# Half of the local attention's projections laid into its own steps, and the prompt's head-norm squares moved to ScalarE, in a four-layer flow-matching mixer

### What is the reference?

```python
def mixer_layer(x, shift, scale, gate, norm_g, w_in, lam, lam_init, diff_g, sink, w_f, w_out,
                rope_a=None, rope_b=None, ctx=None):
    h = rms_norm(x, norm_g) * (1.0 + scale) + shift
    proj = h @ w_in
    qa, ka, va, qbq, kbk, vbv, uc, z = jnp.split(proj, split_points(), axis=-1)
    ...
    if ctx is None:                      # prompt, 256 tokens
        oa = diff_attention(qa, ka, va, lam)
        ob = sink_attention(qbq, kbk, vbv, sink)
    else:                                # sample, 2048 tokens and 256 of context
        oa = diff_attention(apply_rope(qa, cos_a, sin_a), k_all, v_all, lam)
        ob = banded_sink_attention(apply_rope(qbq, cos_b, sin_b), apply_rope(kbk, cos_b, sin_b),
                                   vbv, kc_b, vc_b, sink)
    oa = (rms_norm(oa, diff_g) * (1.0 - lam_init)).reshape(b, s, A_WIDTH)
    oc = fourier_mix(uc, w_f)
    mix = jnp.concatenate([oa, ob, oc], axis=-1) * jax.nn.silu(z)
    return x + gate * (mix @ w_out), new_ctx
```

### What does the change do?

In the sample layers, the dense stretch ahead of the window steps keeps the q, k, v units of blocks 0 and 1 and the context keys; those of blocks 2 and 3 become `late_units`, cut into parts and laid into the window steps ahead of head 0's units. A new `place_window` spreads these parts by their size, not by their number. The first window step of each block waits for the rotated queries and keys that it needs, where before one wait at the first step covered all. The weight load for the modulation is issued behind the first half of the window's masks. In heads 1 to 3 the context key unit stands four steps later.

In the prompt, head 0's first key, value and query units move from steps 1 and 2 to the front of block 1; the other units shift accordingly, the output projection of block 0 is spread 4, 2, 2 (before 3, 2, 3), and the next layer's norm units start in step 21, three a step (before four each in steps 20 and 21). The squares of the head norm are summed by ScalarE, behind its division, where VectorE did it one step later; the square of the other half of the residual comes behind the division. VectorE's normalisation of a head stands ahead of the step's units.

```diff
--- before.py
+++ after.py
@@ -230,20 +230,26 @@
 
         u = []
         late = []
-        for b in range(self.nblk):
-            for a in (("q", 4, b), ("q", 5, b), ("k", 4, b)):
-                u.append(a)
-                u.extend(late)
-                late = [(a[0] + "r", a[1], a[2])]
+        for a in (("q", 4, 0), ("q", 5, 0), ("k", 4, 0), ("q", 4, 1), ("q", 5, 1), ("k", 4, 1)):
+            u.append(a)
+            u.extend(late)
+            late = [(a[0] + "r", a[1], a[2])]
         u.append(("v", 4, 0))
         u.extend(late)
-        u.extend(("v", 4, b) for b in range(1, self.nblk))
-        u.append(("ck", 4, 0))
+        u += [("v", 4, 1), ("ck", 4, 0)]
         return u
 
+    def late_units(self):
+
+        u = [("k", 4, 2), ("v", 4, 2), ("kr", 4, 2)]
+        u += [("q", 4, 2), ("q", 5, 2), ("qr", 4, 2), ("k", 4, 3), ("qr", 5, 2), ("v", 4, 3), ("kr", 4, 3)]
+        u += [("q", 4, 3), ("q", 5, 3), ("qr", 4, 3)]
+        return u
+
     def front_units(self, b):
 
-        return [("kv", 4, 2 * b), ("kv", 4, 2 * b + 1), ("q", 4, b), ("q", 5, b), ("kt", 4, b)]
+        first = [("kv", 0, 0), ("kv", 0, 1), ("q", 0, 0), ("kt", 0, 0)] if b else []
+        return [("kv", 4, 2 * b), ("kv", 4, 2 * b + 1), ("q", 4, b), ("q", 5, b), ("kt", 4, b)] + first
 
     def head_units(self, h):
         u = []
@@ -296,8 +302,7 @@
         turns, tail = [], []
         for s in self.steps:
             if s.last:
-                pieces = (((0, "ratio"), (2, "join"), (5, "square")) if self.sample else ((1, "square"),)) if s.h < 4 else (
-                    (0, "sink"),)
+                pieces = (((0, "ratio"), (2, "join"), (5, "square")) if self.sample else ()) if s.h < 4 else ((0, "sink"),)
                 for n, piece in pieces:
                     at = s.i + n
                     if at < len(self.steps):
@@ -326,6 +331,9 @@
 
             slots = [s for s in self.steps[first:first + count] for _ in range(2 if s.last and self.sample else 1)]
             parts = [(u,) + p for u in units for p in self.parts_of(u)]
+            if self.sample:
+                place_window(parts, slots, end)
+                return
             mine = [t for t in turns if t[0] < end and t not in done]
             due = 0.0
             for n, s in enumerate(slots):
@@ -349,6 +357,32 @@
                 done.append(t)
                 put(self.steps[max(t[0], slots[-1].i)], (t[1], 0, 1, 1))
 
+        def size(part):
+            whole = {"q": 16, "k": 16, "v": 16, "mod": 8}.get(part[0][0], 1)
+            return whole * (part[2] - part[1]) / part[3]
+
+        def place_window(parts, slots, end):
+
+
+            mine = [t for t in turns if t[0] < end]
+            due = 0.0
+            for n, s in enumerate(slots):
+                due += (sum(size(p) for p in parts) - due) / (len(slots) - n)
+                if mine and s.i >= mine[0][0] and (not parts or parts[0][1] == 0):
+                    done.append(mine[0])
+                    put(s, (mine.pop(0)[1], 0, 1, 1))
+                    due -= 2
+                ended = 0
+                while parts and due >= size(parts[0]) / 2 and ended < 2:
+                    ended += parts[0][2] == parts[0][3]
+                    due -= size(parts[0])
+                    put(s, parts.pop(0))
+            for part in parts:
+                put(slots[-1], part)
+            for t in mine:
+                done.append(t)
+                put(self.steps[max(t[0], slots[-1].i)], (t[1], 0, 1, 1))
+
         def place_head(h, base):
 
 
@@ -358,7 +392,7 @@
                 parts = [(u,) + p for u in units for p in ([(0, 1, 1)] if b == 0 and u[0] == "v" else self.parts_of(u))]
                 for place, part in zip(places, parts):
                     at.setdefault(base + 18 * b + place, []).append(part)
-            at.setdefault(base + 18 + 10, []).append((("ck", h, 0), 0, 1, 1))
+            at.setdefault(base + 18 + 14, []).append((("ck", h, 0), 0, 1, 1))
             return at
 
         def place_mods(units, base):
@@ -367,7 +401,8 @@
         done = []
         mods = [("mod", n, 0) for n in self.mods]
         if self.sample:
-            place(self.head_units(0) + mods[0:1], 0, nw - 3, nw - 3)
+            head = self.head_units(0)
+            place(self.late_units() + head[0:1] + [("qr", 5, 3)] + head[1:] + mods[0:1], 0, nw - 3, nw - 3)
             at = {}
             for h in range(1, 4):
                 at.update(place_head(h, nw + (h - 1) * nd))
@@ -395,23 +430,26 @@
     def prompt_units(self):
 
         out = [[] for _ in self.steps]
-        for n, (h, b) in enumerate([(0, 0), (1, 0), (2, 0), (3, 0), (0, 1), (1, 1), (2, 1)]):
-            out[2 * n + 1] += [("kv", h, 2 * b), ("kv", h, 2 * b + 1)]
-            out[2 * n + 2] += [("q", h, b), ("kt", h, b)]
+        for at, h, b in ((1, 1, 0), (3, 2, 0), (5, 3, 0), (7, 0, 1), (9, 1, 1), (12, 2, 1)):
+            out[at] += [("kv", h, 2 * b), ("kv", h, 2 * b + 1)]
+            out[at + 1] += [("q", h, b), ("kt", h, b)]
         out[15] += [("kv", 3, 2), ("kv", 3, 3)]
         for d in range(8):
-            out[16 + (d > 2) + (d > 4)].append(("out", d, 0))
-        out[18] += [("sq", 0, 0)]
-        out[19] += [("q", 3, 1), ("sq", 1, 0)]
-        out[20] += [("kt", 3, 1), ("ss", 0, 0)] + [("nm", k, 0) for k in range(4)]
-        out[21] += [("nm", k, 0) for k in range(4, 8)]
+            out[16 + (d > 3) + (d > 5)].append(("out", d, 0))
+        out[17] += [("sq", 0, 0)]
+        out[19] += [("kt", 3, 1), ("q", 3, 1), ("sq", 1, 0)]
+        out[20] += [("ss", 0, 0)]
+        for k in range(8):
+            out[21 + k // 3].append(("nm", k, 0))
         return out
 
     def parts_of(self, u):
 
         if self.sample and 0 < u[1] < SIDE and u[0] in ("q", "k", "v"):
             return [(0, 1, 2), (1, 2, 2)]
-        if self.sample and u[1] == 0:
+        if self.sample and u[0] == "v" and u[1] == SIDE:
+            return [(0, 1, 2), (1, 2, 2)]
+        if self.sample and u[1] in (0, 4, 5):
             if u[0] in ("q", "k"):
                 return [(0, 3, 8), (3, 6, 8), (6, 8, 8)]
             if u[0] == "v":
@@ -967,9 +1005,11 @@
         QT, KT = bufs["head"][h]["QT"], bufs["head"][h]["KT"]
     else:
         QT, KT = bufs["QTb"][s.job[0] - 4], bufs["KTb"]
-    if s.first and s.job[0] < 5 and (not lay.sample or s.job[1] == 0):
+    if s.first and (lay.sample and (h == SIDE or s.job[1] == 0) or not lay.sample and s.job[0] < 5):
         mine = [u for u in lay.order if u[1] in ((h,) if h < 4 else (4, 5)) and u[0] in ("q", "k", "qr", "kr", "kt", "ck")]
         mine = [u for u in mine if not lay.shuffled(u) and (lay.sample or u[2] == s.job[1])]
+        if lay.sample and h == SIDE:
+            mine = [u for u in mine if u[2] <= (s.job[1] if u[0][0] == "q" else s.job[1] + 1)]
         wait_all(pe, M.act_wrote, [(g,) + u for u in mine if lay.by_act(u)])
         wait_all(pe, M.dve_wrote, [(g,) + u + (("add",) if u[0] in ("qr", "kr") else ()) for u in mine if not lay.by_act(u)])
     for lane in range(2):
@@ -996,9 +1036,11 @@
                 taker, name = (M.act_wrote, (g, "o0", s.job, 2)) if bank == 4 else (M.dve_wrote, (g, "o", s.job, 3))
             bk, sig, v = M.psum.open_bank(bank, (g, "O", s.job, bank), taker, name)
             emptied[bank] = (sig, v)
-        if s.job[0] < 5 and (not lay.sample or s.job[1] == 0):
+        if s.job[0] < 5 and (not lay.sample or h == SIDE or s.job[1] == 0):
             kind = "v" if lay.sample else "kv"
             mine = [u for u in lay.order if u[1] == h and u[0] == kind and (lay.sample or u[2] // 2 == s.job[1])]
+            if lay.sample and h == SIDE:
+                mine = [u for u in mine if u[2] <= s.job[1] + 1]
             if lay.sample:
                 wait_all(pe, M.act_wrote, [(g,) + u for u in mine if lay.by_act(u)])
                 wait_all(pe, M.dve_wrote, [(g,) + u for u in mine if not lay.by_act(u)])
@@ -1463,7 +1505,14 @@
     bufs = M.path_bufs(lay)
     n = lay.jobno[(h, qb)]
     rs, ss = bufs["rs"][n % lay.nu], bufs["ss"][n % lay.nu]
-    act.wait_ge(M.dve_wrote, M.dve_wrote.at((g, "ss", h, qb)))
+    if lay.sample:
+        act.wait_ge(M.dve_wrote, M.dve_wrote.at((g, "ss", h, qb)))
+    else:
+        for qt in range(4):
+            act.wait_ge(M.dve_wrote, M.dve_wrote.at((g, "o", (h, qb), qt)))
+            act.e.activation(out=bufs["squares"][:, qt * 128:(qt + 1) * 128], in_=bufs["U"][n % lay.nu][:, qt, 0:128],
+                             func=AF.Square, accum_out=ss[:, qt:qt + 1]).then_inc(M.act_wrote.up((g, "ss", h, qb)), 1)
+        act.wait_ge(M.act_wrote, M.act_wrote.at((g, "ss", h, qb)))
 
     h0, qb0 = list(lay.jobno)[n - lay.nu]
     act.wait_ge(M.dve_wrote, M.dve_wrote.at((g, "obf", h0, qb0)))
@@ -1500,10 +1549,10 @@
         act_op(M, act, (g, "E", s.i), out=bufs["ET"][s.i % lay.net][:, :, 0:s.width], in_=M.psum.ap[:, b0:b0 + 2, 0:s.width],
                func=AF.Exp, scale=SCALE)
```

(18 more changed lines are left out.)

### What did one profiled run look like?

One profiled execution on the slowest core, in us unless ns is written; L12 is line 12 of the kernel. 1 busy time (PEld: TensorE's weight loads), 2 busy tenths in 40 slices (PEclk: granted clock), 3 DMA queues, 4 the chain that ended last, 5 costly groups with the idle time before them and its releaser, 6 DMA issues.

```text
span 3207.3 us, 70774 instructions; the slowest of 8 cores (3196.5 to 3207.3 us)
## 1 busy us (share of the span) xinstructions
PE 2936.0 (92%) x26768; PEld 1759.8 (55%) x26768; DVE 1617.7 (50%) x4057; ACT 2014.5 (63%) x2675; POOL 329.9 (10%) x512
## 2 busy tenths in 40 slices
PE   5989999998999999989999998999998879899896
PEld 3545666544566654456666454566655645556463
DVE  3355664534556545355564626555455443635445
ACT  3547888552788875268889435888845544546453
POOL 0122000001300000130000012100001111010100
PEclk8999999999999999999999999999999989999998
DMA  9512222325222122411223240211026847564451
GB/s 189 104 17 26 26 26 41 55 36 77 26 27 26 28 35 34 73 23 18 27 26 54 42 71 3 23 13 16 15 80 133 119 59 101 80 81 87 44 99 55
DMA packets 285354, 169.83 MB, mean 53 GB/s; under 512 B 168544, under 2 KB 276320, under 8 KB 282976
## 3 DMA queue, kind: packets, MB, share of 16 engines
q0 software_dynamic: 228544, 99.11, 26.1%
q1 hardware_dynamic: 56480, 66.20, 6.7%
HBM read 230.81 MB, written 33.55 MB: 82 GB/s over the span
## 4 chain that ended last, share of the span: by engine, by line
PE 72%; ACT 9%; DVE 8%; issue 6%; DMA 3%; POOL 1%; SPq 0%; another core or an unknown queue 0%; DVEq 0%; ACTq 0%; POOLq 0%
PE ps L641 34%; PE ps L1019 16%; PE ps L905 10%; PE ps L982 10%; ACT arena L1163 7%; DVE arena L1582 2%; DVE arena L1595 2%; DMA arena<-dfts 1%; DVE mixT L1582 1%; ACT arena L1167 1%; POOL arena L2178 1%; DVE xT L1582 1%; DMA wblk<-w_in 1%; PE ps L701 1%; PE ps L946 1%
## 5 line engine op out<-in xcount | busy, mean ns | idle before, releaser
L1163 ACT ACTIVATE arena<-ps 128x1024 bf16<-128x1024 f32 (+2 forms) x1430 | 1371.7, 1020 | 333.4 <-PE ps L982 277.3
L1019 PE MATMUL ps<-arena 128*128 128x129 bf16 (+1 forms) x11232 | 806.8, 219 | 48.5 <-ACT arena L1163 19.9
L1019 PEld LDWEIGHTS ps<-arena 128*128 128x128 bf16 x11232 | 616.9, 98 | 339.2 <-issue 336.3
L982 PE MATMUL ps<-arena 64*128 64x512 bf16 (+3 forms) x3168 | 513.1, 362 | 55.9 <-ACT arena L1163 28.2
L1582 DVE TENSOR_TENSOR arena<-arena 128x512 f32<-128x512 bf16 (+2 forms) x594 | 408.6, 691 | 108.4 <-ACT arena L1163 61.3
L905 PE MATMUL ps<-hT,wblk 128*128 128x512 bf16 x1536 | 392.6, 386 | 0.0
L1595 DVE COPY arena<-ps 128x387 f32<-128x387 f32 (+4 forms) x344 | 157.5, 500 | 362.5 <-PE ps L1019 327.7
L641 PE MATMUL ps<-hT,wblk 128*128 128x512 bf16 x1280 | 287.9, 387 | 25.2 <-DMA wblk<-w_in 14.9
L982 PEld LDWEIGHTS ps<-arena 64*128 64x128 bf16 x3168 | 144.8, 93 | 289.1 <-issue 212.7
L641 PE MATMUL ps<-wblk,hT 128*128 128x128 bf16 (+1 forms) x3584 | 281.1, 235 | 5.9 <-DVE arena L1939 3.5
L1595 DVE CAST arena<-ps 128x512 bf16<-128x512 f32 x176 | 121.4, 690 | 299.4 <-PE ps L905 179.9
(11 more groups left out here) (136 smaller groups left out, 2528.0 us busy)
## 6 DMA issues: line engine op xcount, KB each, us to landing
wblk<-w_ada POOLq DMA_DIRECT2D x20, 1024.0 KB, 9.1
wblk<-w_in POOLq DMA_DIRECT2D x76, 256.0 KB, 6.6
arena<-dfts SPq DMA_DIRECT2D x16, 1024.0 KB, 7.1
wblk<-w_in POOLq DMA_DIRECT2D x12, 1024.0 KB, 10.5
wblk<-w_out POOLq DMA_DIRECT2D x10, 1024.0 KB, 8.5
arena<-xs SPq DMA_DIRECT2D x16, 512.0 KB, 10.8
mixT<-w_in POOLq DMA_DIRECT2D x20, 256.0 KB, 6.2
ys<-arena SPq DMA_DIRECT2D x8, 512.0 KB, 8.3
```

Source lines behind the costliest of these rows:

```text
L982: mm = pe.e.matmul(out=M.psum.ap[:, b0 + lane, col:col + n * 128], lhsT=KT[rows, j * 128:(j + 1) * 128], rhs=QT[rows, s.q0 + qt0 * 128:s.q ...
L1019: mm = pe.e.matmul(out=acc, lhsT=et[:, lane, col + t * 128:col + (t + 1) * 128], rhs=vv, start=bank not in begun, stop=s.last, skip_group_ ...
L1163: return act.e.activation(**kw).then_inc(M.act_wrote.up(name), 1)
```

### How long did it take before?

| what | us |
|---|---|
| time, median of 3 | 3212.88 |
| lowest and highest of the 3 | 3212.52, 3604.65 |
| the profiled execution, its own time | 3208.29 |
| its span (slowest core) | 3207.3 |
| spans of the eight cores | 3196.5 to 3207.3 |
| TensorE busy | 2936.0 (92%) |
| ScalarE busy | 2014.5 (63%) |
| VectorE busy | 1617.7 (50%) |
| GpSimd busy | 329.9 (10%) |
| chain that ended last: TensorE | 72% |
| the same: ScalarE, VectorE, issue, DMA | 9%, 8%, 6%, 3% |

### Faster or slower?

| | before | after |
|---|---|---|
| time, median of 5 (us) | 3212.88 | 3193.42 |
| lowest to highest (us) | 3212.03 to 3604.65 | 3189.18 to 3519.11 |
| span of the profiled execution (slowest core) | 3207.3 | 3188.1 |
| ScalarE busy | 2014.5 | 2051.4 |
| VectorE busy | 1617.7 | 1591.2 |

A forecast was written before the change was run, and what follows sets the result against it. The prediction took the kernel to be bound by TensorE nearly everywhere. Gains of 14 us (window steps) and 12 us (later norm), less 6 us (squares), made 20 us, so 3193 us, 0.6% faster, range 3168 to 3217 us.

The forecast's parts named there:

- The joined window steps: Sample layers: moving projections from the dense stretch into the window steps saves 3.5 us a layer, 14 us for four.
- ceiling of 9.9 us a layer: Sample layers' window stretch: at most 6.6 us of idle TensorE plus 3.3 us of clock loss can be won.
- The clock part: Sample layers' window stretch: 3.3 us a layer, 0.06 x 55.4, is lost to a granted clock of 0.94.
- The squares on ScalarE: Prompt's early steps: ScalarE rises to about 9.2 of 10 us, sometimes delaying an exponential; costs 1.5 us a layer, 6 us.
- The prompt's placement: Late prompt steps: starting the next norm a step later, in smaller portions, saves 4 us in each of three layers, 12 us.
- strongest case for a slower kernel: Prompt head steps become ScalarE-bound (36 us), late rotations stall window steps; less 14 us of gains, about 3235 us.

### Why the time came out right while the terms did not

The forecast was 3193 us and the measured time is 3193.42 us. The kernel got 19.5 us faster mainly because a finished head's transposition no longer waits for a PSUM bank that another unit holds, about 13 us of it. The forecast had no term for that. The agreement of the times is mostly luck: each of the forecast's three terms had the wrong size or sign, the main cause was left out, and the errors cancelled.

**The main cause was left out of the sum.** The change also puts the unit that transposes the context keys of heads 1 to 3 four steps later. That one line, made alone in the kernel before, gave 3199.27 us against 3216.05, ratio 0.9936 (0.9888 to 0.9984). By the stages of the profiles it is worth 1.05 us for each of the twelve heads, about 13 us, and it is most of the 22 us that the sample part gained. Before, the context keys sat in the one PSUM bank that the head steps use for units, while VectorE first did a 2.29 us rotation and only then the 0.28 us copy; the finished head's transposition, next in line for that bank, waited 0.90 us. Four steps later the context keys come behind the transposition, and the wait is gone. The forecast never looked at the heads' steps, though the diff touched them: it read the rows of the dense stretch, the window steps and the prompt. It could have been read from the trace before, where twelve rows of a core show a transposition that waits 0.90 us (one of them 1.25) for a VectorE copy of another unit. In the kernel's text the head steps use four PSUM banks for scores and three for the products, and leave one for all units. The Trainium skill, PSUM — Partial Sum Buffer, section "Specifications (TRN2)", gives eight banks per partition, and the kernel's text agrees with that count.

**The joined window steps: right place, term too large.** For laying half of the local projections into the window steps the forecast took 3.5 us a layer, 14 us, out of a ceiling of 9.9 us a layer: 6.6 us of idle TensorE in the window steps and 3.3 us lost there to a granted clock of 0.94. Made alone, the join gave 3206.08 us against 3216.05, ratio 0.998 (0.9966 to 0.9994), 6 us. Of the idle time, 7.4 us a layer averaged over eight cores and four layers, 6.2 us are left; they belong to the start of the steps and to places where TensorE waits for a copy by ScalarE. The clock part was read from one core and one layer, and a low one: averaged alike, the clock in the window steps was 0.97 before and is 0.98 after, so there was about half as much to win as the 3.3 us, and next to nothing of it came. What clock was won lies behind the window steps, in the first 20 us of head 0's steps (0.93 before, 0.98 after). The loss at the start of the dense stretch stayed, with 0.81 of an 18 us stretch against 0.89 of 31 us, about 3.4 us either way.

**The squares on ScalarE: wrong sign.** For moving the prompt's squares from VectorE to ScalarE the forecast charged 6 us, because ScalarE would be busy 9.2 of 10 us and hold up an exponential now and then. Its estimate of the busy time was good: ScalarE's total rose by 36.9 us, 1.15 us for each of 32 heads, against 1.14 forecast. But made alone with the new order on both engines, it shortened the prompt part from 705.5 to 700.3 us. The hold-ups that the forecast charged cost less than the edit saved. The order that came with it helped: the division now stands ahead of a 1.9 us square of the residual, and a wait of 1.49 us of the next products became one of 0.18 us in each of the four layers, 5.2 us in all, as much as the whole saving. Other waits moved too, so how much of the 5 us is the squares' and how much the order's is open.

**The prompt's placement: wrong sign.** The forecast promised 12 us from starting the next norm a step later, which was to end a wait of 6.03 us of the head's transposition. That wait did go, but in the changed kernel the next gate projection waits 5.25 us for the norm instead. Placement alone left the prompt part at 706.1 us (before 705.5, ratio 1.0002). Taken back in the changed kernel it gave 699.8 us against 707.4, so there it costs 8 us. Putting the norm's start alone back gained nothing (708.2 us), so the loss is in the other moves, the head's units put to the front and the rest spread. It is not a loss in waits: TensorE was idle for 102.9 us of the changed kernel's prompt part and for 101.7 us with the old placement. It is a loss in pace: for the same matmuls it was busy 603.8 us against 598.4. In one layer two groups of 32 matmuls took 5.17 and 4.99 us where the old placement has them at 3.65. The forecast's idea of less waiting was not empty: with the squares on VectorE the placement took TensorE's idle time from 106.5 to 100.3 us, but its busy time rose from 598.9 to 605.8 us. The forecast had no term for that. Which of the moved units lowers the clock was not tried.

**The sum.** Forecast: 14 + 12 - 6 = 20 us. Measured by single changes: 13 (context keys) + 6 (join) + 5 (squares and order) - 8 (placement beside the squares) = 16 us, where the whole change gave 19.5 us with an interval of 13 to 26 us. The prompt part as a whole lost 2 us where 6 us of gain were forecast. The time lies in the range of 3168 to 3217 us and within the 2% that had a chance of 0.94; the forecast gives no working for either, and its own strongest case for a slower kernel, 3235 us, lies outside its range.

### What carries over to other kernels?

Price every hunk of a diff, also the one-line ones: a unit that holds the only free PSUM bank while its copy stands behind slower work on the copying engine delays whoever needs the bank next, and shifting it behind that user costs nothing. Moving work out of a dense stretch pays only the idle time and clock that the receiving steps really have, and those are read as a mean over cores and layers: one row showed a clock of 0.94 where the mean was 0.97. When one wait ends, look for what ends next; here removing a 6 us wait only uncovered one of 5 us, and two edits that each took 5 to 6 us of idle time took 4 us together. And look at busy time besides idle time: the placement's 6 us of waits came back as 7 us of slower matmuls.

### What was not expected of the hardware?

Four sums of squares on ScalarE show as pairs of an ACTIVATE of 0.30 us and an ACTIVATION_READ_ACCUMULATOR of 0.19 us that overlap, so a pair takes 0.29 us from start to start; on VectorE the same sum took 0.28 to 0.29 us and a read of 0.08 us, 0.21 us from start to start. Moving them therefore costs ScalarE 1.15 us a head and frees 0.83 us on VectorE.
